# Eight small matmuls of ones ahead of the wait of each of the last eight value rounds

### Which function is being tuned?

```python
def block(args):
    xb, eb, gb = args                     # tokens, chosen experts, gates
    a = jax.nn.gelu(jnp.einsum('td,thkd->thk', xb, expert_u[eb]), approximate=False)
    wgt = (gb * a).astype(xb.dtype)
    return jnp.einsum('thk,thkd->td', wgt, expert_v[eb])
...
x = h + peer_ffn(rms_norm(h, norm2_g[l]), ...)
return rms_norm(x, final_norm_g)
```

### What was edited?

Eight matmuls of `keep_busy` (128x128 ones by 128x128 ones, float32, into PSUM bank 7) are put in front of the wait for the rows of rounds 56 to 63. `EIGHT` is 8.

```diff
@@ -92,6 +92,7 @@
 EARLY_DOTS = 4
+FILLED = 8
 EIGHT = TOPK // 2
@@ -1270,6 +1271,8 @@
                 b, k = divmod(r, TOPK)
                 if k == 0:
                     pe.wait_ge(s_spread, b + 1)
+                if r >= ROUNDS - FILLED:
+                    keep_busy(EIGHT)
                 gathered(pe, g)
                 v_rows = buffer(FIRST_GATHER + g)
```

### What does the profiler show before the change?

How to read it: one execution, slowest core, us unless ns; L and a number is a source line. 1 busy time by engine, 2 the same in 40 slices (tenths; PEclk the granted TensorE clock), 3 DMA queues, 4 the chain that set the end, 5 groups by cost and what they waited for, 6 DMA issues and landing times.

```text
span 745.0 us, 6984 instructions; the slowest of 8 cores (741.4 to 745.0 us)
## 1 busy us (share of the span) xinstructions
PE 549.9 (74%) x2698; PEld 301.0 (40%) x2698; DVE 369.6 (50%) x654; ACT 139.6 (19%) x200; POOL 199.7 (27%) x163
## 2 busy tenths in 40 slices
PE   7999999999999999998930464555555454545665
PEld 6776764886788689454410111111111101111111
DVE  3966795263125431556899994343333433333101
ACT  5827764222232121212100000000000000000101
POOL 0110000000001000004446568844444535444000
PEclk9999999999999999999965687656555575566799
DMA  8998856999976497999999999999999999999995
GB/s 254 337 342 291 274 192 216 333 347 297 324 238 242 170 322 241 336 345 314 338 339 337 348 322 347 338 342 341 332 343 338 334 343 336 345 326 344 336 340 214
DMA packets 32530, 230.95 MB, mean 310 GB/s; under 512 B 3665, under 2 KB 3937, under 8 KB 4849
## 3 DMA queue, kind: packets, MB, share of 16 engines
q0 software_dynamic: 19104, 137.26, 54.1%
q1 hardware_dynamic: 13106, 92.89, 36.7%
q10 hardware_dynamic: 288, 0.37, 0.1%
HBM read 229.97 MB, written 0.52 MB: 309 GB/s over the span
## 4 chain that ended last, share of the span: by engine, by line
PE 48%; DVE 19%; another core or an unknown queue 15%; DMA 11%; issue 4%; POOL 2%; ACT 1%; DVEq 0%; POOLq 0%; ACTq 0%
DMA ring<-peer_u,vbuf 9%; DVE ring L1755 7%; PE psum L874 5%; PE psum L1278 4%; PE psum L797 4%; PE psum L909 3%; PE psum L799 3%; PE psum L798 3%; DVE late L1755 3%; PE psum L841 3%; PE psum L847 3%; PE psum L848 3%; DVE ring_more L1755 2%; PE psum L898 2%
## 5 line engine op out<-in xcount | busy, mean ns | idle before, releaser
L1278 PE MATMUL psum<-ring,late 128*64 128x512 f32 x240 | 85.6, 855 | 96.2 <-DMA ring<-peer_v,vbuf 65.5
L1755 DVE SCALAR_TENSOR_TENSOR ring<-ring,late 128x2048 f32<-128x2048 f32 x35 | 79.8, 2293 | 88.3 <-DMA ring<-peer_u,vbuf 88.3
L1278 PE MATMUL psum<-late 128*64 128x512 f32 x160 | 58.4, 871 | 48.2 <-DMA late<-peer_v,vbuf 37.0
L1278 PEld LDWEIGHTS psum<-ring,late 128*64 128x64 f32 x240 | 19.1, 175 | 163.2 <-DMA ring<-peer_v,vbuf 101.8
L552 POOL DMA_INDIRECT ring<-peer_v,vbuf x30 | 49.9, 1665 | 52.7 <-PE psum L1278 43.5
L552 POOL DMA_INDIRECT ring<-peer_u,vbuf x35 | 44.5, 1271 | 66.7 <-PE psum L887 43.8
L1278 PE MATMUL psum<-ring_more,late 128*64 128x512 f32 x112 | 37.6, 808 | 24.7 <-DMA ring_more<-peer_v,vbuf 24.7
L764 ACT ACTIVATE vbuf<-vbuf 128x16 f32<-128x16 f32 x4 | 0.9, 216 | 284.7 <-DVE ring L1755 124.7
L1294 DVE TENSOR_TENSOR w_parts<-ring,w_parts 128x2048 fp32r<-128x2048 f32 x16 | 36.7, 2291 | 32.6 <-ACT w_parts L564 32.5
L1278 PEld LDWEIGHTS psum<-late 128*64 128x64 f32 x160 | 12.9, 178 | 92.6 <-DMA late<-peer_v,vbuf 56.7
L797 PE MATMUL psum<-act,w_parts 128*128 128x512 f32 (+1 forms) x128 | 49.1, 384 | 0.0
(11 more groups left out here) (283 smaller groups left out, 941.7 us busy)
## 6 DMA issues: line engine op xcount, KB each, us to landing
ring<-weights SPq DMA_DIRECT2D x59, 1024.0 KB, 12.6
late<-weights SPq DMA_DIRECT2D x13, 1024.0 KB, 15.9
ring<-x_t SPq DMA_DIRECT2D x7, 1024.0 KB, 17.5
ring_more<-weights SPq DMA_DIRECT2D x4, 1024.0 KB, 13.1
late<-x_tok SPq DMA_DIRECT2D x2, 1024.0 KB, 8.5
ring<-x_tok SPq DMA_DIRECT2D x2, 1024.0 KB, 13.2
late<-sub_keys POOLq DMA_DIRECT2D x1, 1024.0 KB, 12.3
ring<-peer_u,vbuf POOLq DMA_INDIRECT x35, 37.5
```

What stands on the lines that cost most here:

```text
L1278: last = nc.tensor.matmul(psum[OWN * e:OWN * (e + 1), H_BANKS[i]], spread[:, b % 2, k], v_rows[:, BLOCK * c:BLOCK * (c + 1)], start=False, ...
L1755: nc.vector.scalar_tensor_tensor(out=row, in0=row, scalar=1.0, in1=n2, op0=ALU.mult, op1=ALU.mult, accum_out=dots[:, r:r + 1]).then_inc(s_ ...
```

### How fast was the old version?

| | |
|---|---|
| time, median of 3 runs | 747.05 us (746.18 to 775.35) |
| profiled execution | 746.76 us |
| its span on the slowest core, core 0 | 745.0 us (all cores 741.4 to 745.0) |
| TensorE busy (matmul) | 549.9 us, 74% |
| VectorE busy | 369.6 us, 50% |
| ScalarE busy | 139.6 us, 19% |
| GpSimd busy | 199.7 us, 27% |
| moved by DMA | 230.95 MB, mean 310 GB/s |
| mean granted clock, core 0 | 0.837 |

### Faster or slower?

The edit cost 0.86% of the run time.

The changed kernel takes 753.42 us (median of 6 runs, 752.82 to 754.11) where the kernel before takes 747.28 us: a ratio of 1.0086 with a 95% interval of 1.0077 to 1.0096, so 6.1 us or 0.9% slower. The ratio is taken from the runs in which neither half of the chip showed a lower clock and a longer time than the other.

What follows compares the result with a forecast made beforehand. The prediction took TensorE's own order, not the DMA, to set the pace after the first filled round: eight times filler plus round, 8 x 3.65 = 29.2 us, adds 6.0 us. 747.05 + 6.0 = 753 us, range 750 to 758.

Steps and rivals of the forecast that it cites:

- Where the end is set: Last 45 us: TensorE waits for value rows, no other engine is busy, and its own order sets the end.
- No clock to win: Last value rounds: the granted clock is already 1.00, so the fillers have no clock to give back.
- Nothing else moves: After the last rounds: closing steps unchanged, no gather waits for these rounds any more, so nothing comes back.
- The price of a filler: Ahead of each of the last eight rounds: 0.11 us a pass, so 16 passes take 1.75 us, an estimate.
- The sum: Last eight rounds: 8 x 3.65 = 29.2 us from 716.42, last round ends at 745.6 instead of 739.6, plus 6.0 us.
- every core would gain about alike: Whole kernel: the plus 6.0 us was claimed to fall on every core about alike.
- The rival that would have been over 2% slower: Last eight rounds: passes of 0.22 us, 3.5 us of filler a round, 8 x 5.4 = 43 us, 767 us; chance 0.05.
- The rival in which nothing changes: Last eight rounds: fillers fit the 1.0 us gaps, under 0.07 us a pass, staying at 747 us; no separate chance.

### Why was the prediction right?

**The main cause.** TensorE reaches the wait of each of the last eight value rounds about 1 us before the rows do. The eight fillers ahead of each wait take 1.98 us, so TensorE, and no longer the transfer, sets the pace: a round every 3.85 us where the rows come every 2.9 us, and nothing follows in which the lag could be made up. The kernel went from 747.28 to 753.42 us (6.1 us, ratio 1.0086, interval 1.0077 to 1.0096). It is shown from three sides. With two fillers a round, 0.64 us of work that fits into the idle time, the kernel took 747.23 us, as before. With sixteen it took 767.94 us. With the same 64 fillers eight rounds earlier, where the last eight rounds still had idle time to give, it took 747.42 us, as before.

**Where the end is set: held.** The prediction said that TensorE's own order sets the end, as the last round's end releases the closing steps. In the changed kernel the chain that ended last runs without a break through filler, round, filler, round to the closing steps.

**No clock to win: held.** The granted clock was 1.00 (2.4 GHz) from 715 to 730 us before the change and is 1.00 after it. Before the change TensorE already worked 1.94 us out of each 3 us there.

**Nothing else moves: held.** The prediction left the transfers out, since GpSimd has issued the last gather by then. On the slowest core the last rows landed between 734 and 737 us in both kernels; after the change they wait at least 7 us for TensorE.

**The price of a filler: right by the pass, with one term missing.** The prediction took 0.11 us a pass, from the later part of the 32 passes at the kernel's start, and so 1.75 us for 16. The passes measure 0.111 us: sixteen fillers take 3.76 us and eight take 1.98 us, a difference of 1.78 us for 16 passes. But each group also costs 0.20 us once, which the start of the kernel, with one long group, could not show: 0.20 + 16 x 0.111 = 1.98 us. Over eight rounds that is 8 x 0.20 = 1.6 us too little. The round was put at 1.90 us and takes 1.87 us in this order, so the pace was put at 3.65 us and is 3.85 us. (Rounds that follow each other without fillers take 1.76 us, so a round has 0.11 us more here as well.)

**The sum: 6.0 us forecast, 6.1 us measured, close by luck, as two errors offset.** The forecast counted 29.2 us from the end of round 55 on core 0, at 716.42 us. It takes 8 x 3.85 = 30.8 us. But round 55's end wanders between the cores and from run to run (712.1 to 716.4 us in the trace before, 712.3 to 715.3 us after), and the slowest core of the changed kernel left it at 715.3 us. So 1.6 us too little for the work and 1.1 us too much for the start nearly cancel: the last round ended at 746.16 us where 745.6 us was forecast. The forecast that every core would gain about alike did not hold either. In the two profiled executions the cores' spans grew by 4.6 to 10.2 us, 6.7 us in the mean (743.2 to 749.9 us): the rows came at other times on each core, and the new pace is the same on all. The range of 750 to 758 us held all this.

**The rival that would have been over 2% slower** had passes of 0.22 us, as at the very start of the kernel. Passes that slow do occur at the lower clock: in the kernel with the fillers eight rounds earlier the first group of eight took 3.71 us, with a granted clock of 0.50 (1.2 GHz) from 670 to 697 us, where TensorE had idled 2.5 to 3.5 us before each round; the next one took 1.98 us. At the kernel's start the profile shows a granted clock of 1.00 beside the slow passes, and why they were slow there stays open. In the last eight rounds the granted clock was 1.00 and no filler ran at the slower rate.

**The rival in which nothing changes** had the fillers fit into the gaps of 1.0 us. That wants 1.0 / 16 = 0.06 us a pass (the prediction said 0.07); they take 0.111 us.

**What a filler is made of.** With 32 moving columns instead of 128 and the same weights, eight fillers took 1.90 us instead of 1.98 us and the kernel 753.47 us. So the moving columns do not set the price. The load of the weights fits the rows: the sixteen loads cover 1.86 us without a break, and elsewhere in the kernel before, 47 passes with 64 instead of 128 columns of weights take 2.78 us, 0.059 us each. But no run changed the fillers' weights alone. The Trainium skill, page "TensorE: Matmul & The Clock Gate", section "LDWEIGHTS (loading the stationary operand)", puts a load at its number of weight columns divided by 1.2, in nanoseconds; for 128 columns that is an estimate of 107 ns. The 0.111 us a pass measured here agrees with it as a spacing; the record of one load lasts 0.192 us in the profile, as the records overlap.

### What carries over to other kernels?

Work put ahead of a wait is free only as long as it is shorter than that wait: compare the length of the group (here 1.98 us) with the idle time in the brackets of the timeline (about 1 us), round by round. Beyond it the excess adds up over the rounds and is paid in full if they are the last ones, and is given back if later rounds have idle time. Fillers meant to raise a clock have nothing to raise where the granted clock is 1.00 already; read that first. A filler made narrower in its moving columns alone, 32 instead of 128, was hardly cheaper here (1.90 instead of 1.98 us for eight), so reduce the number of fillers.

### What did the runs show of the hardware?

- A group of float32 matmuls of 128x128 by 128x128 between groups of other weights costs 0.20 us once and 0.111 us for each of its passes, two to a matmul (0.64 us for 4 passes, 1.98 us for 16, 3.76 us for 32). What the 0.20 us consist of was not tried. The value round ahead of a group takes 0.11 us more as well (1.87 instead of 1.76 us).
- At that size the moving columns hardly count: 32 instead of 128 took a group of 16 passes from 1.98 to 1.90 us.
- Value rounds that follow each other without fillers take 1.76 us each, and eight of them made up some 9 us of lag behind rows that had come every 2.9 us.
